# Next norm late in units 2 and 4, layer 1's Toeplitz tables by banks in 16 portions, sample convolution terms ahead of the scales

## The edit

Three things. In units 2 and 4 as in unit 0, the next unit's squares, sum of squares and root come after the tail's last gate and its output tile 3; and in all three, scales 5 to 7 now come before `x_out` of tile 7. Layer 1's Toeplitz tables are made one bank at a time in the side accumulator and copied by ScalarE in 16 portions of 256 elements per partition, three in each of steps 4 to 7 of unit 2's tail, four after the root. The four VectorE operations that prepare the samples' convolution terms stand ahead of the eight scales, and the copy of the two history columns is left out in the last block of a layer.

```diff
@@ -32,6 +32,7 @@
 ROUND = float(1.5 * 2.0 ** 23)
 CG = CH + 2
 AHEAD = 6
+LATE = (0, 2, 4)
 V_N1, V_N2, V_NF, V_PSC, V_CW, V_CB, V_END = 0, 16, 32, 40, 56, 188, 232
 NTM = TBP + NSM
 CB = CH + NSM
@@ -88,7 +89,8 @@
 
 
 DN0 = [(FT * m + 15) // 16 for m in range(KT + 1)]
-TABLES_AT = [(), ("taps0", "bin0"), ("bin1",), ("taps1", "bin2"), ("bin3",), ("toep0",), ("toep1",), ("toep2",)]
+TABLES_AT = [(), ("taps0", "bin0"), ("bin1",), ("taps1", "bin2"), ("bin3",), (), (), ()]
+BANKS_AT = [(), (), (), (), (0, 1), (2,), (3, 4), (5,)]
 
 
 
@@ -113,10 +115,8 @@
             if m % 2 == 0:
                 yield ("w", "out", v, m // 2)
             yield ("p", "out", v, m)
-            if m == (1 if v else 3) and v + 1 < NU:
+            if m == (3 if v in LATE else 1) and v + 1 < NU:
                 yield ("norm", "n1", v + 1)
-            if m == 2 and v == NBLK - 1:
-                yield from tables(1, "toep3")
 
     def mixer_head(v, ffn):
         for c in range(8):
@@ -377,6 +377,8 @@
     s_tap = sem("dve_taps")
     s_bin = sem("act_Bin")
     s_toe = sem("act_Toep")
+    s_ptq = sem("pe_Toep_bank")
+    s_toq = sem("act_Toep_half_bank")
     s_co = sem("dve_Cout")
     s_erp = sem("dve_E_phase")
     s_rl = sem("act_root_table")
@@ -645,6 +647,12 @@
                 ins = e.matmul(pt[:, a, 0:512], lhsT=sel[l][:, j, :], rhs=tapb[:], start=True, stop=True)
             ins.then_inc(s_ptb, 1)
 
+        def toep_bank(j):
+            side(j % 2, s_toq, 2 * j + 2)
+            if j == 0:
+                e.wait_ge(s_tap, 4)
+            e.matmul(pside[:, j % 2, 0:512], lhsT=sel[1][:, j, :], rhs=tapb[:], start=True, stop=True).then_inc(s_ptq, 1)
+
         def tables(l, name):
             if name[:4] == "taps":
                 tap_tile(l, int(name[4]))
@@ -715,7 +723,9 @@
             cb = chunks(v)
             e.wait_ge(s_hp, 2 * v + (1 if v == 0 and i < 2 else 2))
             if blk(v) == 0:
-                e.wait_ge(s_toe, 4 * lay(v) + 4)
+                e.wait_ge(s_toe, 4)
+                if lay(v) > 0:
+                    e.wait_ge(s_toq, 16)
                 e.wait_ge(s_co, 2 * lay(v) + 2)
             if is_last(v):
                 e.wait_ge(s_hsi, lay(v) + 1)
@@ -779,6 +789,8 @@
                 if v == NBLK - 1:
                     for name in TABLES_AT[m]:
                         tables(1, name)
+                    for j in BANKS_AT[m]:
+                        toep_bank(j)
                 glu(v, m, "z2")
                 if v > 0 or m >= AHEAD:
                     gates(v, m, "gp")
@@ -809,10 +821,11 @@
                             ins = e.matmul(pt[:, hi, 0:n], lhsT=wt[:, k, (m % 2) * 128:(m % 2) * 128 + 128], rhs=mg[:, k, hi * n:hi * n + n],
                                            start=k == 0, stop=k == KT - 1)
                     ins.then_inc(s_po, 1)
-                if m == (1 if v else 3) and v + 1 < NU:
+                if m == (3 if v in LATE else 1) and v + 1 < NU:
                     stats("n1", v + 1)
-                if m == 2 and v == NBLK - 1:
-                    toep_tile(1, 3)
+                if m == 3 and v == NBLK - 1:
+                    toep_bank(6)
+                    toep_bank(7)
 
         e.wait_ge(s_init, 4)
         stats("n1", 0)
@@ -958,6 +971,15 @@
                 e.wait_ge(s_smr, l + 1)
             e.copy(out=Toep[:].rearrange("p g (q j) -> p j (g q)", j=8)[:, 2 * i:2 * i + 2, :], in_=pm("toep%d" % i, l, 0)[:]).then_inc(s_toe, 1)
 
+        def toep_half_bank(q):
+            j, c = q // 2, 16 * (q % 2)
+            e.wait_ge(s_ptq, j + 1)
+            if q == 0:
+                e.wait_ge(s_bt, 4)
+                e.wait_ge(s_smr, 2)
+            e.copy(out=Toep[:].rearrange("p g (q j) -> p j g q", j=8)[:, j, c:c + 16, :],
+                   in_=pside[:, j % 2, 16 * c:16 * c + 256].rearrange("p (g q) -> p g q", q=16)).then_inc(s_toq, 1)
+
         def tables_out(l, name):
             if name[:3] == "bin":
                 bin_out(l, int(name[3]))
@@ -1069,20 +1091,27 @@
                 e.wait_ge(s_pz, 16 * v + 2 * m + 1)
                 e.activation(out=by_chunk(two(tz[m % 2], n)), in_=by_token(pm("z2", v, m)[:, :, 0:n]), func=AF.Tanh, scale=0.5).then_inc(s_tz, 1)
                 if v > 0 or m >= AHEAD:
+                    if v == NBLK - 1 and m >= 4:
+                        toep_half_bank(3 * (m - 4))
                     gate_out(v, m, 0)
+                    if v == NBLK - 1 and m >= 4:
+                        toep_half_bank(3 * (m - 4) + 1)
                     gate_out(v, m, 1)
+                    if v == NBLK - 1 and m >= 4:
+                        toep_half_bank(3 * (m - 4) + 2)
                 if m == 1 and v - 1 >= NBLK:
                     root("f", v - 1)
-                if m >= 6 and v + 1 < NU and v > 0:
+                if m >= 6 and v + 1 < NU and v not in LATE:
                     for i in range(3):
                         square("n1", v + 1, 3 * (m - 6) + i)
-            if v == 0:
+            if v in LATE:
                 for i in range(6):
-                    square("n1", 1, i)
+                    square("n1", v + 1, i)
             if v + 1 < NU:
                 root("n1", v + 1)
             if v == NBLK - 1:
-                toep_out(1, 3)
+                for q in range(12, 16):
+                    toep_half_bank(q)
             for m in range(6):
                 square("n2", v, m)
 
@@ -1647,23 +1676,26 @@
                 if v - 1 >= NBLK and m in (2, 3):
                     for i in range(4):
                         scale("f", v - 1, 4 * (m - 2) + i)
-                if v + 1 < NU and m == 6 and v > 0:
+                if v + 1 < NU and m == 6 and v not in LATE:
                     square("n1", v + 1, 6)
                     square("n1", v + 1, 7)
             for m in range(KT):
-                if v + 1 < NU and m >= 6 and v > 0:
+                if v + 1 < NU and m >= 6 and v not in LATE:
                     scale("n1", v + 1, 2 * (m - 4))
                     scale("n1", v + 1, 2 * (m - 4) + 1)
+                if v in LATE and m == 7:
+                    for i in range(5, 8):
+                        scale("n1", v + 1, i)
                 x_out(v, m)
-                if v == 0 and m == 1:
-                    square("n1", 1, 6)
-                    square("n1", 1, 7)
-                if v + 1 < NU and m in (4, 5) and v > 0:
+                if v in LATE and m == 1:
+                    square("n1", v + 1, 6)
+                    square("n1", v + 1, 7)
+                if v + 1 < NU and m in (4, 5) and v not in LATE:
                     scale("n1", v + 1, 2 * (m - 4))
                     scale("n1", v + 1, 2 * (m - 4) + 1)
-                if v == 0 and m >= 5:
-                    for i in range((0, 2, 5)[m - 5], (2, 5, 8)[m - 5]):
-                        scale("n1", 1, i)
+                if v in LATE and m in (5, 6):
+                    for i in range((0, 2)[m - 5], (2, 5)[m - 5]):
+                        scale("n1", v + 1, i)
                 if m >= 6:
                     square("n2", v, m)
 
@@ -1705,15 +1737,11 @@
                 e.tensor_copy(out=h2[:, :, 0:2], in_=htail[:]).then_inc(s_hh, 1)
             e.wait_ge(s_hh, u + 1)
             if v == NBLK:
-                e.wait_ge(s_ptb, 20)
+                e.wait_ge(s_ptb, 16)
+                e.wait_ge(s_ptq, 8)
                 e.memset(upT[:, :, 0:16], 0.0).then_inc(s_uph, 1)
             if v < NU and is_last(v):
                 e.memset(usT[:, :, 1:8, CH:CB], 0.0).then_inc(s_uz, 1)
-            for m in range(KT):
-                scale("n2", u, m)
-            e.wait_ge(s_h, 8 * n_at[("n2", u)] + 8)
-            e.tensor_copy(out=htail[:], in_=h2[:, :, TBP:TBP + 2]).then_inc(s_dc, 1)
-            tick()
             if is_last(u):
 
                 def wide(k):
@@ -1727,6 +1755,12 @@
                 tt(cs01[:], cs01[:], stcs[:, :, :, 1], ALU.add).then_inc(s_dc, 1)
                 e.wait_ge(s_dc, tick())
                 tt(cs01[:], cs01[:], wide(V_CB + l * FT), ALU.add).then_inc(s_dc, 1)
+                tick()
+            for m in range(KT):
+                scale("n2", u, m)
+            if not is_last(u):
+                e.wait_ge(s_h, 8 * n_at[("n2", u)] + 8)
+                e.tensor_copy(out=htail[:], in_=h2[:, :, TBP:TBP + 2]).then_inc(s_dc, 1)
                 tick()
             if v < NU:
                 state_in(v)
```

## What the kernel has to compute

```python
for l in range(DEPTH):
    h = rmsnorm(x, norm1_g[l])
    proj = h @ w_in[l]                      # u_pool 512 | u_ssm 512 | gate_pool 1024 | gate_ssm 1024
    y_pool, hp = pool_mixer(u_pool, ...)
    y_s, hr, hi = ssm_mixer(u_ssm, ...)     # 32 groups of 16 channels, 64 complex states each
    y_ssm = glu_out(y_s, w_glu[l])
    x = x + (gate_pool * y_pool + gate_ssm * y_ssm) @ w_out[l]
    h2 = rmsnorm(x, norm2_g[l])
    f, hc = conv_ffn(h2, st_conv[l], w_up[l], conv_w[l], conv_b[l], w_down[l])
    x = x + f
y = rmsnorm(x, norm_f_g)
...
def conv_ffn(h, hist, w_up, conv_w, conv_b, w_down):
    up = h @ w_up
    g, v = up[..., :D_FF], up[..., D_FF:]
    ext = jnp.concatenate([hist.astype(g.dtype), g], axis=1)
    c = conv_b + conv_w[0] * ext[:, 0:L]
    for k in range(1, CONV_W):
        c = c + conv_w[k] * ext[:, k:k + L]
    out = (jax.nn.gelu(c) * v) @ w_down
```

## The kernel as it stood

| | |
|---|---|
| time, median of 3 | 1749.79 us (1749.01 to 1750.22) |
| time of the profiled execution | 1749.58 us |
| its span, slowest core (6) | 1747.9 us; the cores 1742.4 to 1747.9 |
| mean granted TensorE clock, core 6 | 0.980 |
| PE (TensorE) busy | 1640.2 us, 94% |
| DVE (VectorE) busy | 1102.4 us, 63% |
| ACT (ScalarE) busy | 576.0 us, 33% |
| chain that ended last, by engine | PE 78%, DVE 11%, DMA 5%, issue 3%, ACT 3% |
| tail of unit 2, from its step 5 to the next head's first matmul | 681.5 to 736.4 us |
| tail of unit 4, from its first matmul to the next head's first | 1194.2 to 1287.4 us |

### One profiled run, no edit

How to read it: one execution, slowest core, us unless ns; L and a number is a source line. 1 busy time by engine, 2 the same in 40 slices (tenths; PEclk the granted TensorE clock), 3 DMA queues, 4 the chain that set the end, 5 groups by cost and what they waited for, 6 DMA issues and landing times.

```text
span 1747.9 us, 31358 instructions; the slowest of 8 cores (1742.4 to 1747.9 us)
## 1 busy us (share of the span) xinstructions
PE 1640.2 (94%) x11609; PEld 1060.0 (61%) x11616; DVE 1102.4 (63%) x1567; ACT 576.0 (33%) x758; POOL 183.0 (10%) x350
## 2 busy tenths in 40 slices
PE   4949999999999999999999999999899999989996
PEld 2625666666666665566666666666566666655664
DVE  6876688344688588568744568734558855556633
ACT  4713333114333225543302433312333321323321
POOL 1001011110011110001011001111001111001110
PEclk9969999999999999999999999999999999999998
DMA  8818666996666797475699476676857678745663
GB/s 173 143 17 161 111 106 105 170 196 105 111 118 106 135 196 161 73 119 103 102 184 205 79 120 106 109 136 104 206 95 125 107 121 145 156 73 98 109 114 101
DMA packets 123251, 218.75 MB, mean 125 GB/s; under 512 B 64288, under 2 KB 64928, under 8 KB 123040
## 3 DMA queue, kind: packets, MB, share of 16 engines
q0 software_dynamic: 49824, 167.79, 57.5%
q1 hardware_dynamic: 70256, 47.15, 10.5%
q10 hardware_dynamic: 3024, 1.81, 0.4%
HBM read 357.36 MB, written 19.41 MB: 216 GB/s over the span
## 4 chain that ended last, share of the span: by engine, by line
PE 78%; DVE 11%; DMA 5%; issue 3%; ACT 3%; DVEq 0%; SPq 0%; ACTq 0%; POOL 0%; POOLq 0%
PE pm L880 16%; PE pm L904 15%; PE pm L885 15%; PE pm L746 10%; PE pm L762 5%; PE pm L693 5%; PE pm L809 3%; PE pside L667 2%; PE pm L682 2%; PE pm L797 2%; DVE cb L1188 1%; DVE T L1185 1%; ACT Toep L959 1%; DVE h L1188 1%; DVE sc L1185 1%
## 5 line engine op out<-in xcount | busy, mean ns | idle before, releaser
L880 PE MATMUL pm<-h,wr 128*128 128x346 bf16 (+1 forms) x2080 | 332.1, 311 | 5.1 <-DVE a_ff L1185 5.1
L885 PE MATMUL pm<-h,wr 128*128 128x344 bf16 (+1 forms) x2080 | 328.7, 310 | 0.0
L1188 DVE SCALAR_TENSOR_TENSOR cb<-pm,vecs,cb 128x688 f32<-128x688 f32 (+1 forms) x264 | 247.7, 938 | 103.5 <-ACT cb L1145 64.0
L904 PE MATMUL pm<-a_ff,wr 128*128 128x344 bf16 (+1 forms) x2112 | 311.7, 310 | 0.5 <-DMA wr<-down_tiles 0.5
L904 PEld LDWEIGHTS pm<-a_ff,wr 128*128 128x128 bf16 x2112 | 206.2, 98 | 104.3 <-issue 0.8
L880 PEld LDWEIGHTS pm<-h,wr 128*128 128x128 bf16 x2080 | 198.3, 97 | 115.4 <-issue 10.2
L885 PEld LDWEIGHTS pm<-h,wr 128*128 128x128 bf16 x2080 | 201.9, 97 | 106.5
L746 PE MATMUL pm<-h,wr 128*128 128x344 bf16 (+1 forms) x1536 | 243.1, 312 | 6.0 <-ACT tz L1070 2.5
L1161 ACT ACTIVATE cb<-cb 128x688 f32<-128x688 f32 (+1 forms) x132 | 103.2, 782 | 309.4 <-DVE cb L1188 309.3
L746 PEld LDWEIGHTS pm<-h,wr 128*128 128x128 bf16 x1536 | 150.2, 98 | 86.8 <-issue 9.4
L1145 ACT ACTIVATE cb<-pm,vecs 128x688 f32<-128x688 f32 (+1 forms) x132 | 122.3, 927 | 109.1 <-PE pm L880 93.3
(11 more groups left out here) (179 smaller groups left out, 1438.9 us busy)
## 6 DMA issues: line engine op xcount, KB each, us to landing
wr<-up_tiles POOLq DMA_DIRECT2D x132, 512.0 KB, 5.3
wr<-down_tiles POOLq DMA_DIRECT2D x66, 512.0 KB, 7.1
wr<-gate_tiles POOLq DMA_DIRECT2D x48, 512.0 KB, 7.5
wr<-u_tiles POOLq DMA_DIRECT2D x24, 512.0 KB, 5.2
wG<-glu_tiles POOLq DMA_DIRECT2D x48, 256.0 KB, 10.9
wr<-out_tiles POOLq DMA_DIRECT2D x24, 512.0 KB, 5.8
scrx<-X SPq DMA_DIRECT2D x16, 344.0 KB, 13.4
X<-scrx SPq DMA_DIRECT2D x16, 344.0 KB, 21.2
```

Of the source, the lines that this page charges most:

```text
L880: ins = e.matmul(p_g[:, hi, 0:n + 2], lhsT=wt[:, k, 0:128], rhs=h2[:, k, hi * n:hi * n + n + 2], start=k == 0, stop=k == KT - 1)
L885: ins = e.matmul(p_v[:, hi, 0:n], lhsT=wt[:, k, 128:256], rhs=h2[:, k, 2 + hi * n:2 + hi * n + n], start=k == 0, stop=k == KT - 1)
L904: ins = e.matmul(pt[:, hi, 0:n], lhsT=wt[:, f % 16, :], rhs=a_ff[:, k, hi * n:hi * n + n], start=k == 0, stop=k == FT - 1)
L1188: return e.scalar_tensor_tensor(out=out, in0=a, scalar=s, in1=c, op0=op0, op1=op1)
```

## A guess before measuring

TensorE, 94% busy, was taken as the bound, so only its waits could pay: 5.3 us in unit 2, 7 in unit 4 and 0.5 at unit 0's head, 12.8 off 1749.8, gave 1737 us, range 1732 to 1743.

## On the chip

The edit saved 0.85% of the run time.

Five executions of each kernel: before 1750.02 us (1749.01 to 1750.77), after 1735.46 us (1732.48 to 1736.12). The ratio is 0.9915, 95% interval 0.9902 to 0.9928: 14.6 us or 0.8% faster.

What follows compares the result with a forecast made beforehand.

Steps and rivals of the forecast that it cites:

- Copies in portions keep ScalarE open: Unit 2's tail: each 1024-element Toeplitz copy holds ScalarE 4.72 us; portions, three to a step of some 8 us, fit between gates.
- A portion of 1.2 us, new waits of 1 and 1.1 us: Unit 2's tail: a portion takes about 1.2 us; bank 4 waits perhaps 1 us for portion 5, bank 6 1.1 for the logarithm.
- The way to 1755 us: Strided copies stop TensorE in four steps, late root starves heads of units 3 and 5: 18 us lost; chance of slower 0.03.
- Unit 2: net 5.3 us forecast: Unit 2's tail, output tile 3 and head: old waits go, two new waits come, net gain 5.3 us.
- The old waits in the tail: Unit 2's tail: 5.6 us of waits for accumulators freed late, and 1.1 us more in a slow gate matmul group.
- The small waits at the output tiles and the head: Unit 2's output tile 3 and the head: removing small waits there adds about 0.7 us of gain.
- Unit 4: net 7 us forecast: Unit 4's tail: VectorE's squares of a loading X delay merge 7, output tiles and head, together 8.1 us; net gain 7.
- The scales give back about 1 us in unit 4: Head after unit 4's output tiles: with the norm late, scales follow the head closely and give back about 1 us.
- Unit 0's head, 0.5 us: Unit 0's head: with its scales ahead of the last tile's sum, it gains about 0.5 us.
- The convolution terms gain nothing: Samples' convolution terms: moving them gains nothing, as VectorE waited 1.04 us for ScalarE behind them in the last unit.

## Looking back

### Why the kernel became faster, and where the forecast was right

The forecast was 12.8 us off (1737 us, range 1732 to 1743); 14.6 came, 1735.5 us. Its two mechanisms held: a long copy on ScalarE that delays accumulators in unit 2's tail, and squares of a late X that delay VectorE in unit 4's. What missed were sizes, unit 2's (5.3 against 6.2 us) and unit 4's (7 against 9.2 us). Within unit 2 two misses of opposite sign partly cancelled, and that was luck.

**The main cause.** In two places TensorE stood behind one long or blocked instruction of another engine. In unit 2's tail it was the 4.74 us Toeplitz copy. With whole copies put back and everything else of the change kept, the stretch from the first GLU matmul to the first output tile went from 65.6 to 70.6 us; before the change it was 73.0. With the portions kept and the norm of unit 2 put back to its early place it stayed at 65.6, so the portions alone bring all 7.4 us of this stretch. In unit 4's tail it was the squares of an X still being loaded: VectorE stood 7.2 us at them, with the operations that merge the gates of the last step behind them in its queue, and TensorE waited 5.3 us for the first of these. Moving VectorE's two squares behind that merge, with the rest of the norm left early, gave 7.7 of unit 4's 9.2 us. The Trainium skill says in Perfetto Trace Analysis, section Tensor Engine Instruction (MATMUL, LD_WEIGHTS), that ScalarE, VectorE and GpSimd are strict first in, first out. The trace agrees: the merge's first operation had its gate ready at 1254.8 us and came at 1262.1, only after the squares.

**Copies in portions keep ScalarE open.** The forecast's reason was the long hold: the accumulators whose results wait behind the copy come free late. But the change did two things at once, as it also took the Toeplitz tiles out of the three main accumulators. Only the hold counts: with whole copies taken from the side accumulator instead of a main one the stretch was 70.4 us, against 70.6 from the main one. How long the hold is decides. With the three portions of a step in a row, a block of 3.6 us let the next gate matmul wait 0.17 us or not at all; where the copy of a `Bin` table stood in front of the block, 4.5 us together, it waited 0.99; behind an unbroken 4.74 us copy it waited 1.6 to 1.9. The order between the gates is worth 0.7 us net (66.3 us with the portions in a row): it removes these waits and brings the one for bank 4.

**A portion of 1.2 us, new waits of 1 and 1.1 us.** The portions took 1.30 us, the waits 0.7 (bank 4 behind portion 5) and 1.2 us (bank 6 behind the logarithm). With what surrounds them the two waits lengthened TensorE's sequence by 1.0 and 1.35 us, 2.3 against a forecast of 2.1. The way to 1755 us, that 256 elements cost far more than a quarter of a copy and that both heads starve, did not come true: four portions take 5.2 us against 4.74, and each head lost 1.0 us at most.

**Unit 2: net 5.3 us forecast, 6.2 measured** (7.4 less 0.2 less 1.0). Core 1, by the starts of its matmul groups, shows the terms. The old waits in the tail were put at 6.7 us (5.6 of wait and 1.1 of clock) and cost 8.1. A wait row names only the idle time; each of the three waits lengthened the sequence by another 0.3 to 0.4 us around it, and the clock cost 1.35. The small waits at the output tiles and the head were put at 0.7 and cost 1.2. Against that the forecast had nothing for the stretch behind the head: the head's wait was traded for a head that runs at the pace of the scales, and that stretch became 1.0 us longer. The forecast charged this price to unit 4 only.

**The late norm of unit 2** has no term of its own in the forecast, gain or price. The four combinations, from the first GLU matmul of unit 2's tail over output tiles and next head to its down projection, in us:

| | norm early | norm late |
|---|---|---|
| whole copies | 234.3 | 231.6 |
| portions | 226.9 | 228.1 |

Portions alone bring 7.4 us, the late norm alone 2.7, both 6.2. With whole copies the late norm shortens step 7 alone, where the squares stood on ScalarE beside a copy (its wait fell from 2.4 to 1.7 us on core 1, and those of steps 5 and 6 stayed at 1.6 and 1.5). Beside the portions it only costs, 1.2 us.

**Unit 4: net 7 us forecast, 9.2 measured** (median of the cores' sums; by core 7.7 to 9.8). The mechanism was right. Two things made the size too small. The forecast took it from the one core whose rows it read, where TensorE waited 5.3 us and these stretches shrank by 8.1 us; on the others the wait was 3.1 to 7.4 us. And it left out ScalarE's squares of the same X, behind which gate matmuls waited up to 2.3 us beyond the 1.1 that remains. It priced the slow first output tiles, 6.74 us in place of 4.83, but named no reason. The windows show the clock: 0.73 granted during the wait and 0.70 over the 6.8 us after it, where the same stretch has 1.00 after the change. The Trainium skill's TensorE: Matmul & The Clock Gate, section What's actually happening, describes this as a gate that sets the clock by how busy the engine has been, with 1.2 and 2.4 GHz as its levels; that 16 gate matmuls took 3.92 us behind a wait of 3.65 us, and 2.50 without one, agrees.

**The scales give back about 1 us in unit 4.** 0.9 measured.

**Unit 0's head, 0.5 us.** 0.8 measured. Only the scales ahead of the last tile's sum differ there, but no run took them back alone.

**The convolution terms gain nothing.** Right: with only them put back behind the scales the kernel took 1734.7 us, and the stretches that they stand in did not change beyond the spread of the cores.

**Why the slowest core gained 14.6 and not 16.3 us.** The medians of the stretches lose 16.3 us and the mean span 15.0. Most of that difference is loads that single cores met after the change: on core 5 a late X still cost 4 us at unit 4's output tiles, and the stretch ahead of unit 2's tail became 0.7 us longer in the mean, mostly by a new wait on core 4 and a longer one on core 0. The slowest core of the profiled execution lay 3.3 us above the mean before (core 6, with 2.2 us of wait for a weight load in unit 2's tail) and 4.3 us after (core 0, with 4.0 us of wait for the GLU input ahead of that tail). These are the profiled executions, 14.0 us apart; which core is slowest changes from one execution to the next, so this account is argued from their spans, not tested.

### What to carry to other kernels

A long operation of a side engine hurts by its longest unbroken piece, not by its sum: 12 copies of 1.30 us in four steps cost TensorE 0.7 us of wait, where three copies of 4.7 us made the same stretch 5.0 us longer, and 7.4 with the squares in the same steps. Before two cures for one crowded stretch are applied, try each alone; here the second one, moving the norm, costs 1.2 us in unit 2, and pays in unit 4, where the X is late. An instruction that waits for a load belongs behind all work that doesn't need the load, in every engine's queue: with VectorE's squares moved and ScalarE's left, up to 5.6 us stayed on the cores whose load came late.

### What was unexpected of the hardware

The Toeplitz copy and the copy of the `Bin` table are the same work by their forms, 128x1024 from f32 to bf16 out of PSUM, and take 4.74 and 1.01 us. What differs in the code is where they write: `Bin` in runs of 64 neighbours, `Toep` every eighth element, 16 bytes apart. The portions go at nearly the same rate (256 elements in 1.30 us, 5.1 ns each, against 4.6 in the whole copy), so most of the cost grows with the elements. The Trainium skill's SBUF — State Buffer, section on Door 1, the DMA port swizzle, tells of 16-byte lines in SBUF and a penalty for each access that crosses to a new one; the two durations agree with that, though no run here changed the stride alone.

A short wait costs clock as well, and not every one does: with whole copies and the late norm three waits of up to 1.7 us were followed by gate matmuls at full speed (2.55 us for 16), while the wait of 2.6 us in the last step of unit 2's tail before the change was followed by 3.69 us for the same 16, at a granted clock of 0.69.
